# Projections that land tokens by columns: 512 columns at a time, in two chunks of half the rows each

## The diff under test

The columns of form T are now taken 512 at a time (form W), in two chunks: rows 0 to 511 and rows 512 to 1023. Token tile 0 accumulates in one PSUM bank and token tile 1 in the other, over both chunks; the read of tile 0 may begin when its part of the second chunk is done. The last 256 columns of vd keep form T, and the narrow products (if, the router) get a form of their own, N. The number and size of the chunks stay; vml comes after qm in the order, and the second convolution step moves one slot earlier. VectorE makes its sigmoid step once per 512 columns.

```diff
+    def wide(c0, kind, i):
+
+        return [(c0, "W", (kind, i), q) for q in range(2)]
+
+    def unit_chunk(w, c0, form, q):
+        if form == "W":
+            return chunk(w, 4 * q, 4, c0, HC)
+        return chunk(w, 0, KT, c0, 2 * MH if form == "N" else UC)
...
-        units = [(i * UC, "F", ("km", i)) for i in range(XW // UC)] + [(XW + i * UC, "T", ("vm", i)) for i in range(XW // UC)]
-        for i, (c0, form, to) in enumerate(units):
-            step("unit", c=chunk(mem, 0, KT, c0, UC), form=form, to=to, l=l, ex=[], src="mem")
+        units = [(i * UC, "F", ("km", i), None) for i in range(XW // UC)] + wide(XW, "vm", 0)
+        for i, (c0, form, to, q) in enumerate(units):
+            step("unit", c=unit_chunk(mem, c0, form, q), form=form, q=q, to=to, l=l, ex=[], src="mem")
...
-        add("qx", C_QX, XW, "F")
-        units.append((C_IF, 2 * MH, "T", ("if", 0)))
-        add("qm", C_QM, MW, "F")
-        add("km2", C_KM, MW, "F")
-        add("vml", C_VM, MW, "T")
-        add("qd", C_QD, DW, "F")
-
-        q0, q1, k0, k1, v0, v1, d0, *rest = units[3:]
-        units[3:] = [q0, v0, q1, v1, k0, d0, k1, *rest]
-        add("kd", C_QD + DW, DW, "F")
-        add("om", C_OM, MW, "T")
-        add("vd", C_VD, DW, "T")
-        add("g", C_G, 3 * D, "T")
+                units.append((c0 + i * UC, "F", (kind, i), None))
+
+        add("qx", C_QX, XW)
+        units.append((C_IF, "N", ("if", 0), None))
+        add("qm", C_QM, MW)
+        units.extend(wide(C_VM, "vml", 0))
+        add("km2", C_KM, MW)
+        add("qd", C_QD, DW)
+
+        k0, k1, d0 = units[7:10]
+        units[7:10] = [k0, d0, k1]
+        add("kd", C_QD + DW, DW)
+        units.extend(wide(C_OM, "om", 0))
+        units.extend(wide(C_VD, "vd", 0))
+        units.append((C_VD + HC, "T", ("vd", 2), None))
+        for i in range(3 * D // HC):
+            units.extend(wide(C_G + i * HC, "g", i))
         extras = {
-            2: [("memA", 0)], 3: [("memC", 0), ("cacc", 0)], 4: [("memE", 0), ("memA", 1), ("conv", 0)],
-            5: [("memC", 1), ("cacc", 1)], 6: [("memE", 1), ("memA", 2), ("conv", 1)],
+            2: [("memA", 0)], 3: [("memC", 0), ("cacc", 0)], 4: [("memE", 0), ("memA", 1), ("cacc", 1), ("conv", 0)],
+            5: [("memC", 1), ("conv", 1)], 6: [("memE", 1), ("memA", 2)],
...
+            if kind == "unit" and a["q"] == 1:
+                a["u"] = len(gunits) - TT
+            elif kind == "unit":
                 a["u"] = len(gunits)
-                gunits.append("act")
+                gunits += ["act"] * (1 if a["q"] is None else TT)
...
+            if kind == "unit" and a["q"] is None:
                 product[a["u"]] = (chunk_used, a["c"] + 1)
+            elif kind == "unit" and a["q"] == 1:
+                n_unit_done += 1
+                product[a["u"]] = (unit_done, n_unit_done)
+                product[a["u"] + 1] = (chunk_used, a["c"] + 1)
...
+            def wide_unit(kind, i, u):
+                for t in range(TT):
+                    src = ps[:, (u + t) % 2, :]
+                    eng.wait_ge(*product[u + t])
+                    if kind == "vm":
+                        act(vm[:, t, :], src).then_inc(unit_act, 1)
+                    elif kind == "vd":
+                        act(vd[:, t, 0:HC], src).then_inc(unit_act, 1)
+                    elif kind == "vml":
+                        act(vaug[:, t, :, 0:MD], src.rearrange("p (h d) -> p h d", h=MH)).then_inc(unit_act, 1)
+                    else:
+                        dst = so[:, t, :] if kind == "om" else gates[:, i // 2, t, (i % 2) * HC:(i % 2 + 1) * HC]
+                        act(dst, src, ACT.Tanh, scale=0.5).then_inc(unit_act, 1)
...
-                wait_bank(eng, u)
+                if a["q"] != 1:
+                    wait_bank(eng, u)
                 xT = (mthi, mtlo) if a["src"] == "mem" else XT
                 if a["form"] == "F":
                     for f in range(n_ // P):
@@ -872,7 +903,17 @@
                             xt_part(a, f == 0, k)
                             last = mm3(ps[:, u % 2, f * S:(f + 1) * S], parts(w, slice(None), k, slice(f * P, (f + 1) * P)),
                                        parts(xT, slice(None), k), k == 0, k == kt - 1)
-                elif n_ <= 2 * MH:
+                elif a["form"] == "W":
+                    q = a["q"]
+                    for t in range(TT):
+                        if q == 0 and t:
+                            wait_bank(eng, u + t)
+                        for k in range(4):
+                            last = mm3(ps[:, (u + t) % 2, :], parts(xT, slice(None), 4 * q + k, slice(t * P, (t + 1) * P)),
+                                       parts(w, slice(None), k), q == 0 and k == 0, q == 1 and k == 3)
+                        if q and t == 0:
+                            last.then_inc(unit_done, 1)
+                elif a["form"] == "N":
...
+                if kind == "om" and a["q"]:
+                    eng.wait_ge(unit_act, read_count(u + 1))
+                    link(ts(so[:, :, :], so[:, :, :], 0.5, 0.5, ALU.mult, ALU.add))
+                elif kind == "g" and a["q"]:
+                    eng.wait_ge(unit_act, read_count(u + 1))
+                    v = gates[:, i // 2, :, (i % 2) * HC:(i % 2 + 1) * HC]
```

More of the change, by code:

```diff
@@ L103, in mixer_plan, with add @@
         units = []
-        def add(kind, c0, width, form):
+        def add(kind, c0, width):
             for i in range(width // UC):
-                units.append((c0 + i * UC, UC, form, (kind, i)))
-        add("qx", C_QX, XW, "F")
-        units.append((C_IF, 2 * MH, "T", ("if", 0)))
-        add("qm", C_QM, MW, "F")
-        add("km2", C_KM, MW, "F")
-        add("vml", C_VM, MW, "T")
-        add("qd", C_QD, DW, "F")
-        q0, q1, k0, k1, v0, v1, d0, *rest = units[3:]
-        units[3:] = [q0, v0, q1, v1, k0, d0, k1, *rest]
-        add("kd", C_QD + DW, DW, "F")
-        add("om", C_OM, MW, "T")
-        add("vd", C_VD, DW, "T")
-        add("g", C_G, 3 * D, "T")
+                units.append((c0 + i * UC, "F", (kind, i), None))
[13 more added lines that the diff above has]
+            units.extend(wide(C_G + i * HC, "g", i))
         extras = {
-            2: [("memA", 0)], 3: [("memC", 0), ("cacc", 0)], 4: [("memE", 0), ("memA", 1), ("conv", 0)],
-            5: [("memC", 1), ("cacc", 1)], 6: [("memE", 1), ("memA", 2), ("conv", 1)],
+            2: [("memA", 0)], 3: [("memC", 0), ("cacc", 0)], 4: [("memE", 0), ("memA", 1), ("cacc", 1), ("conv", 0)],
+            5: [("memC", 1), ("conv", 1)], 6: [("memE", 1), ("memA", 2)],
             7: [("memC", 2), ("cacc", 2)], 8: [("memE", 2), ("memA", 3), ("conv", 2)],
@@ L136, in mixer_plan @@
         }
-        for s, (c0, n, form, to) in enumerate(units):
-            plan.append(("unit", dict(c=chunk(w, 0, KT, c0, n), form=form, to=to, l=l, ex=extras.pop(s, []), src="x")))
+        for s, (c0, form, to, q) in enumerate(units):
+            plan.append(("unit", dict(c=unit_chunk(w, c0, form, q), form=form, q=q, to=to, l=l, ex=extras.pop(s, []),
+                                      src="x")))
         assert not extras
@@ L171, in hybrid_trunk @@
     mixer_plan(1)
-    plan.append(("unit", dict(c=chunk(moe_router[0], 0, KT, 0, E), form="T", to=("route", 0), l=1, ex=[], src="x")))
+    plan.append(("unit", dict(c=chunk(moe_router[0], 0, KT, 0, E), form="N", q=None, to=("route", 0), l=1, ex=[], src="x")))
     NDC = len(chunks)
@@ L399, in hybrid_trunk @@
         for kind, a in plan:
-            if kind == "unit":
+            if kind == "unit" and a["q"] == 1:
+                a["u"] = len(gunits) - TT
+            elif kind == "unit":
                 a["u"] = len(gunits)
-                gunits.append("act")
+                gunits += ["act"] * (1 if a["q"] is None else TT)
             elif kind == "branch":
@@ L492, in evac @@
         def evac(l, kind, i=None):
-            found = [a["u"] for k_, a in plan if k_ == "unit" and a["l"] == l and a["to"][0] == kind
+            found = [a["u"] + (a["q"] or 0) for k_, a in plan if k_ == "unit" and a["l"] == l and a["to"][0] == kind
                      and (i is None or a["to"][1] == i)]
@@ L662, in xt @@
                     last.then_inc(tr_hi, 1)
+            def wide_unit(kind, i, u):
[11 more added lines that the diff above has]
+                        act(dst, src, ACT.Tanh, scale=0.5).then_inc(unit_act, 1)
             def unit(a):
                 (kind, i), l, u = a["to"], a["l"], a["u"]
+                if a["form"] == "W":
+                    if a["q"]:
+                        wide_unit(kind, i, u)
+                    for name, k in a["ex"]:
+                        extra(name, k, l, a)
+                    return
                 eng.wait_ge(*product[u])
@@ L672, in unit @@
                     act(dst[:, 2 * i:2 * i + 2, :], fm2).then_inc(unit_act, 1)
[L673 to L677, removed]
+                elif kind == "vd":
+                    act(vd[:, :, cols], fm2).then_inc(unit_act, 1)
```

(2 more changed lines are left out.)

## What the kernel has to compute

```python
# SEQ 256 tokens, D_MODEL 1024, DEPTH 2, float32 throughout
for layer in range(DEPTH):
    u = _rmsnorm(x, norm_mix[layer])
    proj = u @ w_in[layer]          # 1024 x 7944
    q_m, k_m, v_m, o_m, if_m, q_d, k_d, v_d, q_x, gate_pre = jnp.split(proj, split_points, axis=-1)
    # widths: 512 512 512 512 8 768 768 768 512 3072
    ...  # conv and silu on q_m, k_m; mLSTM gives h_m; dilated attention gives h_d
    h_m = _headwise_layernorm(h_m, ...) * jax.nn.sigmoid(o_m)
    mem_n = _rmsnorm(mem, norm_mem[layer])
    h_x = _memory_attention(q_x, mem_n, w_mem_kv[layer])   # (mem_n @ w_kv), w_kv 1024 x 1024: keys, then values
    g_m, g_d, g_x = jnp.split(jax.nn.sigmoid(gate_pre), N_BRANCH, axis=-1)
    merged = g_m * (h_m @ w_br_m) + g_d * (h_d @ w_br_d) + g_x * (h_x @ w_br_x)
    x = x + merged @ w_out[layer]
    u = _rmsnorm(x, norm_ffn[layer])
    x = x + (dense SwiGLU in layer 0, top-2-of-8 expert SwiGLU in layer 1)
return _rmsnorm(x, norm_final)
```

## The kernel as it stood

| | before |
|---|---|
| median of 3 runs, us | 1912.97 (1909.98 to 1917.83) |
| span of the profiled execution, us | 1907.4 |
| TensorE matmul busy, us | 1865.9 (98%), x10803 |
| TensorE weight load busy, us | 1626.6 (85%) |
| VectorE busy, us | 1403.1 (74%) |
| ScalarE busy, us | 1070.6 (56%) |
| split of a chunk, mean | ScalarE 1894 ns, VectorE 2286 ns |
| DMA moved | 486.24 MB, mean 255 GB/s |

### One profiled run, no edit

How to read it: one execution, slowest core, us unless ns; L and a number is a source line. 1 busy time by engine, 2 the same in 40 slices (tenths; PEclk the granted TensorE clock), 3 DMA queues, 4 the chain that set the end, 5 groups by cost and what they waited for, 6 DMA issues and landing times.

```text
span 1907.4 us, 27620 instructions
## 1 busy us (share of the span) xinstructions
PE 1865.9 (98%) x10803; PEld 1626.6 (85%) x10803; DVE 1403.1 (74%) x1385; ACT 1070.6 (56%) x925; POOL 16.1 (1%) x33
## 2 busy tenths in 40 slices
PE   8999999999999999999999999999999999999997
PEld 8999998999999999887878878878878788788785
DVE  7677566544558675757888878888888888788886
ACT  4543444433455444336676667667767576676664
POOL 2000000000000000000000000000000000000000
PEclk9999999999999999999999999999999999999999
DMA  7544445455544443538989989989989899899893
GB/s 227 166 154 151 129 155 182 157 191 183 183 152 154 155 152 122 192 132 303 367 301 359 369 294 365 362 297 366 338 321 366 297 363 365 293 368 335 324 369 138
DMA packets 261676, 486.24 MB, mean 255 GB/s; under 512 B 10720, under 2 KB 105056, under 8 KB 261600
## 3 DMA queue, kind: packets, MB, share of 16 engines
q1 hardware_dynamic: 260848, 482.53, 72.3%
q0 software_dynamic: 752, 2.63, 0.4%
HBM read 484.08 MB, written 1.05 MB: 254 GB/s over the span
## 4 chain that ended last, share of the span: by engine, by line
PE 91%; ACT 4%; DVE 2%; issue 2%; ACTq 0%; DMA 0%; DVEq 0%
PE ps L832 27%; PE ps L833 27%; PE ps L834 27%; PE ps L838 6%; ACT w_hi_new L622 2%; PE ps L1129 1%; PE ps L1022 1%; ACT w_hi L622 1%; ACT y_hi L622 0%; ACT L622 0%; DVE w_lo L1221 0%; PE ps L1001 0%; PE ps L973 0%; DVE x L1563 0%; PE ps L854 0%
## 5 line engine op out<-in xcount | busy, mean ns | idle before, releaser
L622 ACT ACTIVATE w_hi<-raw 128x2048 fp32r<-128x2048 f32 x316 | 587.3, 1894 | 80.7 <-PE ps L834 68.1
L1226 DVE TENSOR_TENSOR w_lo<-raw,w_hi 128x2048 fp32r<-128x2048 f32 x192 | 433.0, 2286 | 44.5 <-ACT w_hi L622 44.0
L1221 DVE TENSOR_TENSOR w_lo<-raw,w_hi 128x2048 fp32r<-128x2048 f32 x121 | 277.2, 2291 | 178.9 <-ACT w_hi L622 178.2
L833 PE MATMUL ps<-w_lo,xe_hi 128*128 128x512 f32 x640 | 255.7, 399 | 0.0
L1226 DVE TENSOR_TENSOR w_lo_new<-raw_new,w_hi_new 128x2048 fp32r<-128x2048 f32 x96 | 216.8, 2285 | 24.5 <-ACT w_hi_new L622 24.5
L622 ACT ACTIVATE silu_g<-ps 128x512 f32<-128x512 f32 x67 | 40.1, 598 | 310.7 <-PE ps L834 310.7
L832 PE MATMUL ps<-xT_hi,w_hi 128*128 128x256 f32 x736 | 211.9, 288 | 0.0
L834 PE MATMUL ps<-xT_hi,w_lo 128*128 128x256 f32 x736 | 208.1, 283 | 0.0
L833 PE MATMUL ps<-xT_lo,w_hi 128*128 128x256 f32 x736 | 208.1, 283 | 0.0
L832 PE MATMUL ps<-w_hi,xT_hi 128*128 128x256 f32 (+1 forms) x672 | 200.5, 298 | 0.0
L833 PE MATMUL ps<-w_lo,xT_hi 128*128 128x256 f32 (+1 forms) x672 | 196.8, 293 | 0.0
(11 more groups left out here) (292 smaller groups left out, 3341.2 us busy)
## 6 DMA issues: line engine op xcount, KB each, us to landing
raw<-in_moe_w_up_dram SPq DMA_DIRECT2D x96, 1024.0 KB, 5.0
raw<-in_moe_w_down_dram SPq DMA_DIRECT2D x80, 1024.0 KB, 4.8
raw<-in_moe_w_gate_dram SPq DMA_DIRECT2D x64, 1024.0 KB, 5.0
raw<-in_w_in_dram SPq DMA_DIRECT2D x62, 1024.0 KB, 5.1
raw_new<-in_moe_w_gate_dram SPq DMA_DIRECT2D x48, 1024.0 KB, 5.0
raw_new<-in_moe_w_down_dram SPq DMA_DIRECT2D x32, 1024.0 KB, 4.8
raw_new<-in_moe_w_up_dram SPq DMA_DIRECT2D x16, 1024.0 KB, 5.0
raw<-in_ffn_w_gate_dram SPq DMA_DIRECT2D x11, 1024.0 KB, 5.2
```

What stands on the lines that cost most here:

```text
L622: return eng.activation(dst, src, func, **kw)
L833: eng.matmul(dst, a[0], b[1], start=False, stop=False)
L1221: tt(lo[c % RAW][:, 0:kt * n_], raw[c % RAW][:, 0:kt * n_], hi[c % HI][:, 0:kt * n_].bitcast(f32), ALU.subtract).then_inc(lo_done, 1)
L1226: tt(lo_moe[m % MRAW][:, :], raw_moe[m % MRAW][:, :], hi_moe[m % MHI][:, :].bitcast(f32), ALU.subtract)\
```

## Timing with the edit

The edit saved 0.77% of the run time.

The changed kernel takes 1900.03 us (median of 4 runs, 1898.46 to 1900.95) against 1914.18 us (median of 4, 1909.98 to 1917.83) before on the same chip: ratio 0.9923, 95% interval 0.9905 to 0.9941. It is 14 us faster (11 to 18 by the interval), where 165 us had been forecast.

A forecast was written before the change was run, and what follows sets the result against it. The prediction took TensorE to bound the kernel, busy for all 20 us from 160 to 180 us. From 1913 us it took 170 us for cheaper matmuls and added 5 us for waits: 1748 us, range 1738 to 1762.

The forecast's parts named there:

- The count: Wide products on TensorE: 640 triples of 256-column matmuls become 320 triples of 512, the last 256 columns of vd excepted.
- The price: Wide products on TensorE: 855 ns per 256-column triple, 390 to 396 ns per 512-column matmul, freeing 167 to 173 us.
- The allowance for new waits: Around the mLSTM heads: shorter slots make TensorE wait on VectorE, 2 to 3 us a layer, 5 us in all.
- The strongest way to the other side: Wide products: 512-column matmuls cost 591 ns, 567 us for 960, ending near 1933 us; slower by over 0.5% given 0.01.
- The direction: Whole kernel: faster by over 0.5%, chance 0.97.
- the bound of half a per cent: Whole kernel: limit between the forecast's outcomes; chances faster by over 0.5% 0.97, within 0.02, slower by over 0.5% 0.01.

## Looking back

### Why the prediction missed: durations were summed that overlap

- **The count was right.** 1920 matmuls of 256 columns were to become 960 of 512; the page counts 960 fewer.
- **The price was wrong, and with it everything.** The step that failed is the one that took 855 ns for three matmuls of 256 columns and 390 to 396 ns for one of 512: it multiplied the mean duration of a matmul in the profile by its count, 547 us against 374 to 380, and took 170 us off. A matmul's duration reaches from its start to its modelled end, and the next one starts long before that. The price of a matmul in a busy stream is the distance between starts: 120 ns at 256 columns and 227 ns at 512, so 360 ns for three of 256 and 681 ns for three of 512. The change is thus worth 960 x (2 x 120 - 227) ns = 12 us, and 14 us were measured (11 to 18).
- **How far off follows from the same rows.** A steady matmul lasts 283 ns at 256 columns and 389 at 512, in both cases about 163 ns longer than the distance to the next start. Those 163 ns pass while the next matmul runs, but the forecast counted them once for each of the 960 matmuls taken away, 156 us.
- **The trace of the kernel before already said so.** The forecast quoted a window of 20 us with 162 matmuls in it, which is 123 ns each and not 283. And the three groups of 256-column products of w_in add up to 519 us, more than the 480 us that the two layers' whole mixers took from the memory's values to the dilated branch (240 us each). A sum of durations above the time that went by is proof of overlap. The Trainium skill, "Trainium Kernel Development and Optimization", section "Performance Expectations", calls matmul busy time a bad metric for how close a kernel is to roofline, because matmuls are pipelined; that they overlap, this trace bears out.
- **The main cause of the 14 us is that 960 fewer matmuls are issued; nothing else the change did shows a gain.** With the new chunks, order, banks and early reads all kept, and only each 512-column matmul issued as two of 256, the kernel took 1911.8 us against 1915.1 before (ratio 0.9988, 0.9972 to 1.0003), and the stretch of the first mixer took 240.0 us, as before the change; changed, it took 234.4. With the gates alone put back it took 1909.0 us, keeping 6 us of gain for 384 of 960 matmuls.
- **The allowance for new waits rested on the same price.** 5 us had been allowed for waits of TensorE on VectorE, in slots (one chunk's products and its small steps) said to shrink from 15 to 11 us. The slots were not of that length: 34 of them fill the 240 us of a mixer, on average 7.1 us each before and 6.9 after. The waits for the merged products stayed at 2.1 us; all waits listed in the first 900 us went from 14.5 to 16.2 us.
- **The strongest way to the other side did not occur**, a 512-column matmul at 591 ns. Its duration was 390 to 402 ns as the output projection's had been, but that argument used the same wrong measure; what mattered was the 227 ns between starts.
- **The direction was right, but not by its reasoning.** A gain of 165 us was expected as nearly sure, and one of 0.8% came, near the bound of half a per cent. That it lay beyond the bound was luck, as far as the forecast goes: its reasoning gave no hold on a gain so small.

### What to carry to other kernels

Price matmuls by the distance between their starts, from a timeline or from the count in a window, never by mean duration times count; check every such sum against the time of the stretch it is taken from. For operands in fp32r with one weight load for each matmul, going from 256 to 512 columns is worth about 13 ns for each matmul removed (5% of these products), while going down from 256 to 128 nearly doubles their time (444 against 240 ns for 512 columns). So 256 columns is already close to the knee, the width below which a narrower matmul costs hardly less, and widening further is a small gain to be bought only where banks and order allow it at no cost.

### What the runs showed of the hardware

- Distances between starts, at full granted clock, with one load of 128 columns to each matmul: 111 ns for 128 columns, 120 for 256, 227 for 512. From 256 to 512 they grow by 107 ns for 256 columns, 0.42 ns a column; from 256 down to 128 they fall by 9 ns only. Why 13 ns remain at 512 beside 512 columns at that slope was not explained by a run; it is these 13 ns that one matmul fewer saves.
- The Trainium skill, "TensorE: Matmul & The Clock Gate", section "Back-to-back issue gap", puts the gap of an isolated matmul at the columns over 2.4 plus 2.5 ns, 109 ns at 256 and 216 at 512, and a stream of weight loads and matmuls at about 81 ns at 128 columns and 131 at 512. These traces show 120 and 227 at 256 and 512, and 111 at 128, and the measurement decides. By the rule for the isolated matmul, an estimate, one matmul of 512 in place of two of 256 saves 2.5 ns and not 13, 2.4 us in all.
- The recorded durations of steady matmuls (275 ns at 128 columns, 283 at 256, 389 at 512) are the distances between starts plus 162 to 164 ns, at all three widths. So at 128 columns a matmul lasts two and a half times the distance to the next.
- PSUM reads that may start half a chunk earlier, transfers of 2 KB rows in place of 1 KB, and half as many sigmoid steps on VectorE left the first mixer at 240.0 us together, and no wait of TensorE for any of them stands among its waits before.
